# Depthwise convolution of an encoder's first mixer as 31 taps of sixteen 32x32 tiles, ahead of the output projection

**Profiler page.** How to read it: one execution, slowest core, us unless ns; L and a number is a source line. 1 busy time by engine, 2 the same in 40 slices (tenths; PEclk the granted TensorE clock), 3 DMA queues, 4 the chain that set the end, 5 groups by cost and what they waited for, 6 DMA issues and landing times.

```text
span 3249.3 us, 58762 instructions; the slowest of 8 cores (3240.1 to 3249.3 us)
## 1 busy us (share of the span) xinstructions
PE 3190.2 (98%) x19216; PEld 1462.2 (45%) x19216; DVE 2109.5 (65%) x3367; ACT 1408.3 (43%) x2164; POOL 687.7 (21%) x774
## 2 busy tenths in 40 slices
PE   7999999999999999999999999999999999999998
PEld 3444444444444444444444444444444444444443
DVE  4778784855747557574466767678566476485675
ACT  4556542433324334243777676763233242242331
POOL 5665602112022120220000000001121220211202
PEclk9999999999999999999999999999999999999999
DMA  8899988779899997695455554459556355573551
GB/s 154 164 181 189 171 222 250 224 174 236 208 240 219 190 260 220 189 229 180 150 182 178 174 169 156 160 163 297 180 174 207 133 183 181 163 220 132 171 207 64
DMA packets 210375, 612.86 MB, mean 189 GB/s; under 512 B 112144, under 2 KB 112400, under 8 KB 167824
## 3 DMA queue, kind: packets, MB, share of 16 engines
q1 hardware_dynamic: 202608, 541.81, 53.1%
q0 software_dynamic: 7472, 67.29, 15.7%
HBM read 558.88 MB, written 138.94 MB: 215 GB/s over the span
## 4 chain that ended last, share of the span: by engine, by line
PE 89%; DVE 4%; issue 2%; DMA 2%; SPq 1%; ACT 1%; POOL 1%; DVEq 0%; POOLq 0%; ACTq 0%
PE psb L326 36%; PE psb L492 18%; PE psb L511 13%; PE psb L334 10%; PE psb L648 2%; PE psb L425 2%; PE psb L470 1%; PE psb L606 1%; PE psb L611 1%; PE psb L634 1%; PE psb L480 1%; SPq L1402 1%; DMA R<-res 1%; PE psb L378 1%; PE psb L640 1%
## 5 line engine op out<-in xcount | busy, mean ns | idle before, releaser
L326 PE MATMUL psb<-xb,ring 128*128 128x512 bf16 x6368 | 1380.4, 379 | 4.3 <-DMA ring<-wsrc 2.8
L326 PEld LDWEIGHTS psb<-xb,ring 128*128 128x128 bf16 x6368 | 622.6, 98 | 757.0 <-issue 7.5
L794 ACT ACTIVATE cb<-psb,zero,vec 128x512 f32<-128x512 f32 x352 | 273.1, 776 | 842.9 <-PE psb L326 840.5
L492 PE MATMUL psb<-ring,gbuf 128*128 128x512 bf16 x2640 | 572.2, 379 | 2.9 <-DVE ple L1070 2.9
L492 PEld LDWEIGHTS psb<-ring,gbuf 128*128 128x128 bf16 x2640 | 258.1, 98 | 315.1 <-issue 4.3
L900 DVE TENSOR_TENSOR R<-R,psb 128x512 f32<-128x512 f32 x128 | 83.2, 679 | 462.8 <-PE psb L492 445.4
L855 ACT ACTIVATE Pt<-psb,zero 128x1024 bf16<-128x1024 f32 (+3 forms) x312 | 329.4, 1077 | 101.0 <-PE psb L611 98.5
L1253 POOL TENSOR_TENSOR rs<-mv,epst 128x1 f32<-128x1 f32 x128 | 37.3, 292 | 1499.7 <-DVE mv L908 1499.7
L786 ACT ACTIVATE ge<-cb,vec 128x512 f32<-128x512 f32 x352 | 253.2, 719 | 228.1 <-DVE cb L1008 227.9
L1284 POOL TENSOR_TENSOR R<-R,alpha_t 128x1024 f32<-128x1024 f32 x64 | 149.5, 2357 | 763.8 <-DMA R<-res 763.8
L1005 DVE SCALAR_TENSOR_TENSOR cb<-psb,vec,cb 128x511 f32<-128x511 f32 x352 | 263.6, 749 | 48.4 <-ACT gh L798 15.3
(11 more groups left out here) (123 smaller groups left out, 3070.3 us busy)
## 6 DMA issues: line engine op xcount, KB each, us to landing
ring<-wc SPq DMA_DIRECT2D x304, 1024.0 KB, 7.0
res<-R SPq DMA_DIRECT2D x96, 512.0 KB, 8.0
R<-res SPq DMA_DIRECT2D x96, 512.0 KB, 11.4
wc<-wsrc POOLq DMA_DIRECT2D x44, 1024.0 KB, 15.2
zrow<-zn SPq DMA_DIRECT2D x96, 256.0 KB, 10.3
ring<-wc SPq DMA_DIRECT2D x32, 768.0 KB, 16.3
X<-xN SPq DMA_DIRECT2D x32, 512.0 KB, 13.6
out<-R SPq DMA_DIRECT2D x31, 512.0 KB, 3.5
```

The costliest lines, as they stand in the source:

```text
L326: i = pe.matmul(ps[b], lhsT=w[:, kc * 512 + col:kc * 512 + col + 128], rhs=src[:, kc, :], start=kc == 0, stop=kc == 7)
L492: i = pe.matmul(ps[bs[tb]], lhsT=gbuf[:, j, tb * 128:tb * 128 + 128], rhs=slot(L)[:, j8 * 512:j8 * 512 + 512], start=j == 0, stop=j == NFF ...
L794: act.activation(out=cb[j % 3][:, :], in_=ps[b], func=AF.Identity, bias=zero[:, :], scale=vcol(dw, 2 * NFF + j)).then_inc(*c_act.up((s, t, ...
```

**Starting point.**

| what | value |
|---|---|
| time, median of 3 runs | 3249.17 us (3248.89 to 3249.96) |
| span of the profiled execution, slowest core | 3249.3 us (cores 3240.1 to 3249.3) |
| TensorE busy | 3190.2 us, 98% of the span |
| VectorE / ScalarE / GpSimd busy | 2109.5 / 1408.3 / 687.7 us |
| mean granted TensorE clock, both dies | 0.998 |
| the chain of waits, share of TensorE | 89% |
| phase A | up to about 421 us |

**Task.**

```python
def pool_conv_mixer(x, w_in, pool_w, pool_scale, dw_w, dw_b, cn_g, cn_b, w_out):
    u = x @ w_in                      # 1024 -> 512 (a) + 512 (value) + 512 (gate)
    a, b_val, b_gate = u[..., :512], u[..., 512:1024], u[..., 1024:]
    # A: trailing means of 2/4/8/16 tokens minus a, then one 128x128 matmul per group, scaled
    y_a = jnp.einsum('bsgc,gcd->bsgd', d, pool_w).reshape(bsz, s, D_POOL) * pool_scale
    # B: gated signal, causal depthwise convolution over 31 tokens, LayerNorm, silu
    glu = b_val * jax.nn.sigmoid(b_gate)
    h = causal_dwconv(glu, dw_w, dw_b)          # h[s, c] = sum_k w[k, c] * glu[s + k - 30, c] + b[c]
    y_b = jax.nn.silu(layer_norm(h, cn_g, cn_b))
    return jnp.concatenate([y_a, y_b], axis=-1) @ w_out

# layer 0: x = LN(alpha*x + mixer); x = LN(alpha*x + conv_ffn + ple). Layer 1 the same with attention as mixer.
```

**Change tried.** The convolution reads the gated signal itself. For each of 31 taps, sixteen 32x32 tiles are used: row group r of 32 partitions of each of the four channel groups j, output to partition group j of bank r. The row group is the innermost loop. The copies and `replicate` go. The channels of the convolution come out in another order, which the vectors and rows of `w_out` follow. A pass is now gate and value, `a` with the pool projection of the pass before in it, convolution, and then the output projection of the pass before with the statistics in it. ScalarE takes the convolution from PSUM in three reads (two for the statistics, one to `hbuf`, which was VectorE's). The rest of the post-normalisation moves into the next pass, and the weight blocks load in the new order (gate and value first).

```diff
-            def replicate(t, j):
-                for q in range(4):
-                    b = open_bank(("rp", t, j, q), R6)
-                    pe.wait_ge(*B.emptied(("val", t, j)))
-                    for s in range(4):
-                        i = pe.matmul(ps[b][32 * s:32 * s + 32, :], lhsT=ident[:, 32 * q:32 * q + 32],
-                                      rhs=glu_ext[:, j, 27 + s:539 + s], start=True, stop=True, skip_group_check=True,
-                                      tile_position=(0, 32 * s))
-                    i.then_inc(B.full[b], 1)
             def conv(t):
+                if t == 0:
+                    pe.wait_ge(*cw_dve.at("cw"))
                 for j in range(4):
-                    b = open_bank(("cv", t, j), R6)
-                    for q in range(4):
-                        pe.wait_ge(*B.emptied(("rp", t, j, q)))
-                    for k in range(8):
-                        for q in range(4):
-                            i = pe.matmul(ps[b][32 * q:32 * q + 32, :], lhsT=cw[:, (j * 4 + q) * 8 + k, :],
-                                          rhs=glu4[:, j, q, 4 * k:4 * k + 512], start=k == 0, stop=k == 7,
-                                          skip_group_check=True, tile_position=(0, 32 * q))
-                    i.then_inc(B.full[b], 1)
-                    if j:
-                        cstats(t, j - 1)
+                    pe.wait_ge(*B.emptied(("val", t, j)))
+                bs = [open_bank(("cv", t, r), R6) for r in range(4)]
+                for k in range(TAPS):
+                    for j in range(4):
+                        for r in range(4):
+                            i = pe.matmul(ps[bs[r]][32 * j:32 * j + 32, :], lhsT=cw[32 * r:32 * r + 32, j * TAPS + k, :],
+                                          rhs=glu_ext[32 * r:32 * r + 32, j, k:k + 512], start=k == 0, stop=k == TAPS - 1,
+                                          skip_group_check=True, tile_position=(32 * r, 32 * j))
+                            if k == TAPS - 1 and j == 3:
+                                i.then_inc(B.full[bs[r]], 1)
...
             for t in range(NT):
-                win(t)
+                gate_val(t, (lambda r: cstats(0, r)) if t == 1 else None)
+                a_groups(t, (0, 1))
+                if t:
+                    pool_proj(t - 1, R6)
+                a_groups(t, (2, 3))
+                conv(t)
                 if t:
                     wout(t - 1, R6, t)
-                else:
-                    for j in range(4):
-                        replicate(t, j)
-                if t:
-                    pool_proj(t)
-                conv(t)
-                if t == 0:
-                    pool_proj(t)
-            cstats(NT - 1, 3)
...
# ScalarE, per pass
-                for j in range(4):
-                    for q in range(4):
...
-                        act.activation(out=glu4[:, j, q, 28:540], in_=ps[b], func=AF.Identity, bias=zero[:, :]).then_inc(B.free[b], 1)
...
+                    if t:
+                        act.wait_ge(*ycat_act.at((t - 1, r)))
+                    act.activation(out=hbuf[:, r, :], in_=ps[b], func=AF.Identity,
+                                   bias=vcol("conv_dw_b", r)).then_inc(B.free[b], 1)
...
# VectorE, per pass
+                    if t >= 2:
+                        z_rest(t - 2, j)
...
-                    dve.tensor_scalar(out=hbuf[:, j, :], in0=ps[b], scalar1=vcol("conv_dw_b", j), scalar2=None,
-                                      op0=ALU.add).then_inc(B.free[b], 1)
```

More of the change, by code:

```diff
@@ L23 @@
 NCONV = 4
-W_A, W_GV, W_OUT, W_B, W_K, W_V, W_Q, W_O, W_D = 0, 1, 3, 5, 24, 26, 28, 30, 32
+W_GV, W_A, W_OUT, W_B, W_K, W_V, W_Q, W_O, W_D = 0, 2, 3, 5, 24, 26, 28, 30, 32
+TAPS = 31
 NBLK = 51
@@ L154, in build @@
     hbuf = alloc("hbuf", [4, T], F32)
-    zb = [alloc("zb%d" % i, [T], BF16) for i in range(2)]
-    z2b = [alloc("z2b%d" % i, [T], BF16) for i in range(2)]
+    zb = [alloc("zb%d" % i, [T], BF16) for i in range(4)]
+    z2b = [alloc("z2b%d" % i, [T], BF16) for i in range(4)]
     mean_sb = alloc("mean_sb", [T], F32)
@@ L162, in build @@
     off[0] = high
-    cw = alloc("cw", [128, 32], BF16)
-    glu4 = alloc("glu4", [4, 4, 540], BF16)
+    cw = alloc("cw", [4 * TAPS, 32], BF16)
     ident4 = alloc("ident4", [32], BF16)
+    tmp16 = alloc("tmp16", [16], F32)
+    off[0] = high + 16384
     poolw = alloc("poolw", [512], BF16)
-    tmp16 = alloc("tmp16", [16], F32)
+    dbuf = alloc("dbuf", [4, T], BF16)
+    assert off[0] <= high + 22528
     off[0] = high + 32768
@@ L235, in build @@
         w0_cast = [C("w0_cast%d" % i) for i in range(2)]
-        c_cast = [C("c_cast%d" % i) for i in range(2)]
+        pw_cast = C("pw_cast")
         vec_land = C("vec_land")
@@ L339, in prog_pe, with gate_val @@
             LA = {}
-            def win(t):
+            def gate_val(t, between=None):
                 x = xb[nxb("A", t) % 2]
-                if t == 0:
[L344 to L354, removed]
-                else:
+                if t:
                     pe.wait_ge(*xb_cast[t % 2].at(t))
[L357 to L360, removed]
                 for j in range(4):
                     blk = W_GV + j // 2
-                    if t == 0 and j % 2 == 0:
+                    if t == 0 and j == 0:
+                        LA[blk] = acquire(blk)
+                        names = [("gate", t, 0), ("val", t, 0), ("gate", t, 1), ("val", t, 1)]
+                        bs = [open_bank(nm, R6) for nm in names]
+                        for kc in range(8):
+                            if kc % 4 == 0:
+                                pe.wait_ge(*w0_cast[kc // 4].at("w"))
+                                pe.wait_ge(*x0_cast[kc // 4].at("x"))
+                            for m in range(4):
+                                i = pe.matmul(ps[bs[m]], lhsT=slot(0)[:, kc * 512 + m * 128:kc * 512 + m * 128 + 128],
+                                              rhs=x[:, kc, :], start=kc == 0, stop=kc == 7)
+                                if kc == 7:
+                                    i.then_inc(B.full[bs[m]], 1)
+                    if t == 0 and j < 2:
+                        continue
+                    if t == 0 and j == 2:
                         LA[blk] = acquire(blk)
@@ L366, in win, with a_groups, wout @@
                     feature_group(("val", t, j), R6, slot(LA[blk]), j % 2 * 256 + 128, x)
+                    if between is not None:
+                        between(j)
                 if t == NT - 1:
-                    release(LA[W_A], ("a", t, 3))
                     release(LA[W_GV], ("val", t, 1))
                     release(LA[W_GV + 1], ("val", t, 3))
-            def replicate(t, j):
-                for q in range(4):
-                    b = open_bank(("rp", t, j, q), R6)
-                    pe.wait_ge(*B.emptied(("val", t, j)))
-                    for s in range(4):
-                        i = pe.matmul(ps[b][32 * s:32 * s + 32, :], lhsT=ident[:, 32 * q:32 * q + 32],
-                                      rhs=glu_ext[:, j, 27 + s:539 + s], start=True, stop=True, skip_group_check=True,
-                                      tile_position=(0, 32 * s))
-                    i.then_inc(B.full[b], 1)
-            def wout(t, pool, also=None):
+            def a_groups(t, ms):
+                x = xb[nxb("A", t) % 2]
+                if t == 0 and ms[0] == 0:
+                    LA[W_A] = acquire(W_A)
+                for m in ms:
+                    feature_group(("a", t, m), R6, slot(LA[W_A]), m * 128, x)
+                if t == NT - 1 and ms[-1] == 3:
+                    release(LA[W_A], ("a", t, 3))
+            def wout(t, pool, stats_of=None):
                 if t == 0:
@@ L393, in wout @@
                         token_group(("A", t, "z", tb, h), pool, ycat, tb, slot(LA[W_OUT + h]))
-                    if also is not None:
-                        replicate(also, tb)
+                        if stats_of is not None and 1 <= 2 * tb + h <= 4:
+                            cstats(stats_of, 2 * tb + h - 1)
                 if t == NT - 1:
@@ L405, in cstats @@
                             pe.wait_ge(B.free[q], n)
[L406 to L410, removed]
+                pe.wait_ge(*zb_act.at((t, r, 0)))
+                m = pe.matmul(ps[6], lhsT=onesA[:, :], rhs=zb[r][:, :], start=r == 0, stop=r == 3)
@@ L411, in cstats @@
+                pe.wait_ge(*zb_act.at((t, r, 1)))
+                q = pe.matmul(ps[7], lhsT=onesA[:, :], rhs=z2b[r][:, :], start=r == 0, stop=r == 3)
+                if r == 3:
                     m.then_inc(B.full[6], 1)
                     q.then_inc(B.full[7], 1)
-                else:
-                    q.then_inc(*stat_pe.up((t, j)))
             def conv(t):
+                if t == 0:
+                    pe.wait_ge(*cw_dve.at("cw"))
                 for j in range(4):
-                    b = open_bank(("cv", t, j), R6)
-                    if t == 0 and j == 0:
```

(151 more changed lines are left out.)

47 lines of the change are left out of this document (20 added, 27 removed).

**Forecast.** TensorE was taken to bound the changed stage: seven passes gain 7 x 5.8 = 41 us, shorter gaps at the stage's end about 1 us, so 3249 - 42 = 3207 us, range 3197 to 3255 us.

**Outcome.** New time over old: 1.0458, so slower.

The kernel with the change takes 3396.4 us (median of 4 runs, 3389.6 to 3411.7) against 3249.6 us: ratio 1.0458, 95% interval 1.0421 to 1.0495. The forecast was 3207 us. The profiled execution spans 3410.2 us on its slowest core, core 1, and 3335.1 us on its fastest; before, the cores lay within 9.2 us.

The account below looks back on a forecast made before the run.

Parts of the forecast that it names:

- A pass and its array time: Steady phase A pass: 37.1 us other matmuls, 7.3 us convolution, 0.5 us gaps; 44.9 us, down from 50.7 us.
- Whether the pairs can be issued: New convolution: a weight load and matmul must start every 13.5 ns; the engine can probably just about do it.
- the other outcome: New convolution: bursts not kept up, 30 ns a pair, 14.9 us, pass 52.5 us, kernel about 3263 us; slower had chance 0.18.
- I expect no new wait: Stage that changes: VectorE and ScalarE lose work, a whole convolution precedes the output projection, so no new wait.
- The first pass: First pass gains next to nothing: the second's input lands at 58.3 us; the old kernel began it at about 58.6 us.

**Why the prediction was wrong.**

The main cause is the supply of instructions to TensorE. The new convolution puts 992 instructions where some 7 us of array work stand. They come in blocks of 256, and once the engine has used what it holds, each further block comes about 4 to 11 us after the last, and up to 80 us after it in the last pass, for 2.0 us of work. The gaps, 166.1 us on the slowest core, end when instructions land: from the end of a packet of the instruction queue to the restart it took 1.4 us in the median of 184 gaps. With the old convolution kept and only its matmuls cut so that it had 1024 instructions too, the old kernel became 3.5% slower and showed the same gaps; with 8 of 31 taps, one block, the new convolution ran without any after the first pass.

**A pass and its array time.** The forecast took 0.216 us per tap from the wide matmuls and asked whether sixteen tiles run together. They do: up to 32 matmuls in flight, 2.00 us for 128 pairs, 7.7 us for a convolution against 7.3 us forecast. This step held.

**Whether the pairs can be issued.** Here the forecast failed. It saw four pairs start within 50 ns in the old convolution, one short burst, and concluded that the engine "can probably just about do it", for all 992 instructions. It named the other outcome itself, bursts that cannot be kept up, at 30 ns a pair and 3263 us. The direction was that one, but the size was too small: with its gaps the convolution took 14.6 us in a good pass (144.6 to 159.2 us), 29 ns a pair, and 27.8 us (198.1 to 225.9 us), 56 ns a pair, in a bad one. The old kernel held a hint that the forecast leaves out: in its last pass the convolution, with only 256 instructions in it, waits 3.65 us with no releaser, and a packet of the instruction queue ended at 411.26 us, 1.4 us ahead of the restart.

```profile
412.62 3.60 PE L425 MATMUL psb<-glu,cw 128*32 128x512 bf16 x32 [3.65 <-issue]
```

The Trainium skill, in "Runtime: NRT & Kernel Launch", section "Instruction fetch mechanics", says that the sequencer refills a FIFO in 16 KiB blocks of 256 instructions over a DMA queue of its own; the runs of exactly 128 pairs agree. It adds that crossing a block's border is mostly hidden, which holds for most wide matmuls here, at 27.6 us for 256 instructions (128 x 0.216), and not for tiles that use 256 instructions in 2.0 us. With 8 of 31 taps a late block stopped wide matmuls too, for 28.3 us beside the slow transfers of the last pass.

**No term for the other transfers.** The page before shows the transfer engines busy for more than 80% of phase A; the forecast gave them no price. Passes with three weight conversions took 65.8 and 66.1 us, those with two 53.4 to 59.7 us. With the conversions cut to a sixteenth, blocks came every 4.0 to 4.3 us and the kernel took 3292 us, so 105 of the 147 us lost came back. On the slowest cores 79 us of that lie in the last pass, which holding back one transposed load cured nearly as well (see below), so the two gains do not add up; passes 3 to 7 became 46.5 us shorter. Spreading the taps without touching the conversions left the middle passes at 56 to 65 us. How a transfer holds up a block is not shown: the packet of the block itself takes 1.0 us, and the delay lies ahead of it.

**The last pass.** It took 144.6 us on the slowest core, 58.7 us before. There the late blocks meet a transposed load for phase B and three conversions, issued within 17 us of each other; all become slow at once (100 and 83 us to land). Holding back the transposed load alone brought the pass to 70.4 us and the kernel to 3339 us, 57 us less; making the conversions light brought it to 65.4 us. So it takes both, but the pair does not always do it: in the old kernel the load landed in 21 us, though its three conversions also start within 21 us of it, and in 31 us at most with the taps spread. With 8 taps it was slow on five of eight cores, so a convolution of 992 instructions is not needed. What decides stays open.

**The clock.** While TensorE starved from 460 to 490 us, the granted clock stood at 0.50, its 1.2 GHz level, and the next 128 pairs took 3.3 to 3.6 us instead of 2.00. Over phase A the mean granted clock was 0.85 (0.99 before); of the some 29 us of busy time that the lighter convolution should have taken away there, 10.4 us came, so the lower clock cost about 18 us beside the idle time (an estimate from the busy times of 390.3 and 379.9 us). The forecast took the full clock throughout.

**"I expect no new wait."** This failed in small: 6.9 us behind VectorE at the start of phase B. And with supply mended, by light conversions and spread taps, a pass is 47.8 us and not the 44.9 us forecast: 1.8 us of waiting for ScalarE ahead of the projection and 1.2 us at changes between wide and narrow tiles were sized at 0.5 us together, and the taps take 0.4 us more. The kernel then takes 3263 us and is 0.3% slower than the old one: passes 3 to 8 gain 20 us, but the first two still starve and lose 16.9 us, and the start of phase B takes 9.6 us longer. What this layout gives with those mended too was not measured.

**The first pass.** That the input would set the start of the second pass (58.3 us) failed too: it landed at 55.4 us, and the starved first convolution ended at 63.2 us.

**What to carry to other kernels.**

Count instructions per microsecond wherever matmuls are packed into small tiles: here one block of 256 instructions, 128 pairs, came every 4 us at best and often only every 9 to 11 us beside heavy transfers, so a stretch that uses more than about one block in that time stalls however well the array is filled. A burst of starts within 50 ns says nothing of a rate over 10 us; equal counts between gaps without a releaser (x128, x128) are the mark of late blocks. Such stretches belong among wide matmuls and away from conversions and transposed loads, and it takes both: only spreading and lighter traffic together brought a pass below its old 50.7 us, to 47.8 us.

**What the runs showed of the hardware that was not expected.**

- Sixteen 32x32 tiles with weights renewed each time keep 15.6 ns from pair to pair, against 13.5 ns if the array alone set the rate. The Trainium skill, in "TensorE: Matmul & The Clock Gate", section "Wait — 56ns, not 53.3ns?", says that start-to-start never drops below about 25 ns; over sixteen tiles the trace shows less.
- Nearly every gap of the starved convolution ends about 1.4 us after a 16,384-byte packet of the instruction queue, and the packet itself takes about 1.0 us.
- From its start a convolution ran at most 233 pairs (466 instructions) without a gap, and after the first gap 128 at a time.
- A single late block can stop TensorE for 76.6 us (core 0, last pass) while the packets of the instruction queue take 0.4% of the span of the 16 transfer engines.
- Cores that run the same program drifted apart by 75.1 us in one execution, 70.6 us of it through gaps of this kind (171.6 us on core 1 and 101.0 us on core 6).
